# Hybrid encoder block on eight cores: tiles normed three ahead, x2 stored through ScalarE's queue, loads reordered, both table products on GpSimd

## The diff under test

- Projection: ScalarE and VectorE norm tile i + 3 in iteration i, not i + 2, and three tiles before the loop.
- Attention: GpSimd makes both products of each part, into two pairs of buffers (`pa2`, `pb2`); VectorE only adds. GpSimd begins when the transposes of u are through. The load of `wgc[2]` goes between GpSimd's products at b = 13; only `wgc[3]` is left behind the last score.
- Gates: the first gates use banks 0, 1, 2, 3, 6, 7 and then 0 to 3; ScalarE takes two sigmoids ahead of `trig(0)` and `trig(1)`, not six; VectorE makes `frac(0)` and `frac(1)` ahead of its wait for the last table store.
- Merge: x2 is stored through ScalarE's queue, a block's four tiles behind the sigmoids of the next block's `glu`; SyncE keeps the loads. `glu(1)` comes ahead of TensorE's wait for w_out; SyncE waits for w_out ahead of `load_sg(1)` and the x tiles 2 and 3. The loads of feed-forward weights are issued a block later.
- Offsets of the gate weights, of `sgo[0]`, and of the feed-forward weights in SBUF move; w_down becomes six views.

```
--- before.py
+++ after.py
@@ -115,6 +115,7 @@
         es_r = [view(po + 32 + i * 32, [8], F32) for i in range(2)]; po += 96
+        rc = [view(po + i * 16, [4], F32) for i in range(2)]; po += 32
         assert po <= XS_OFF
@@ -168,7 +169,6 @@
         ao = [view(R4 + 6144 + i * 1024, [512]) for i in range(2)]
-        rc = [view(R4 + 8224 + i * 16, [4], F32) for i in range(2)]
 
@@ -189,18 +189,18 @@
         BB1, BB2 = B1t, B2t
-        stage = [view(R4 + 8448 + i * 8192, [2, 2048]) for i in range(2)]
+        stage = [view(R4 + 8192 + i * 8192, [2, 2048]) for i in range(2)]
         raw = [view(R4 + 24832 + i * 2048, [2, 2, 256]) for i in range(2)]
-        pa = view(R4 + 28928, [2, 16, 16], F32)
+        pa2 = [view(o, [2, 16, 16], F32) for o in (R4 + 28928, R2 + 50432)]
         pb2 = [view(R4 + 30976 + i * 2048, [2, 16, 16], F32) for i in range(2)]
...
 
-        wgc = [view(XS_OFF, [8, 512]), view(XS_OFF + 8192, [8, 512]), view(R2 + 24576, [8, 512]), view(R2 + 32768, [8, 512])]
+        wgc = [view(XS_OFF, [8, 512]), view(XS_OFF + 8192, [8, 512]), view(R2 + 16384, [8, 512]), view(R2 + 32768, [8, 512])]
         hTg = [view(R2 + i * 8192, [8, 512]) for i in range(2)]
-        sgo = [view(R2 + 16384 + i * 24576, [8, 512]) for i in range(2)]
+        sgo = [view(R2 + 24576 + i * 16384, [8, 512]) for i in range(2)]
         AB = [view(R2 + 49152 + i * 4096, [2, 2, 256], F32) for i in range(2)]
@@ -215,7 +215,7 @@
         sgl = [view(R4 + 32768 + i * 1024, [512]) for i in range(4)]
-        wab = view(R2 + 24576, [4, 1024])
+        wab = view(R2 + 16384, [4, 1024])
         wsb = view(R2 + 32768, [4, 1024])
@@ -230,9 +230,9 @@
         freed = view(R1, [8, NM, MB])
-        wfg = [view(R1 + 73728, [8, 512])] + [freed[:, :, 2 * c] for c in range(4)] + [view(R1 + 65536, [8, 256])]
-        wfu = [view(R1 + 81920, [8, 512])] + [freed[:, :, 2 * c + 1] for c in range(4)] + [view(R1 + 69632, [8, 256])]
-        wfd = view(R1 + 90112, [NMF, 1024])
+        wfg = [view(R2 + 8192, [8, 512])] + [freed[:, :, 2 * c] for c in range(4)] + [view(R1 + 65536, [8, 256])]
+        wfu = [view(R2 + 24576, [8, 512])] + [freed[:, :, 2 * c + 1] for c in range(4)] + [view(R1 + 69632, [8, 256])]
+        wfd = [view(R2 + o, [w, 1024]) for o, (_, w) in zip((16384, 32768, 40960, 49152, 57344, 65536), CH)]
         W2 = R1 + 135168
@@ -368,7 +368,7 @@
             if q < 10:
-                return bank((0, 1, 2, 3, 2, 3, 6, 7, 0, 1)[q])
+                return bank((0, 1, 2, 3, 6, 7, 0, 1, 2, 3)[q])
             return bank(2 + q % 2 if q < 116 else 2 + (q - 116) % 6)
@@ -576,12 +576,12 @@
                 PE.wait_ge(kev_done, 16)
-            elif 6 <= q < 8:
+            elif 4 <= q < 6:
                 PE.wait_ge(wev_done, 96)
...
                 PE.wait_ge(mod_done, 64)
-            elif q >= 4:
-                PE.wait_ge(sg_done, (3, 4, 0, 0, 1, 2, 5, 6)[q - 4] if q < 12 else q - 1 if q < 122 else q - 5)
+            elif q >= 6:
+                PE.wait_ge(sg_done, q - 5 if q < 10 or q >= 122 else q - 1)
             for k in range(8):
@@ -721,10 +721,11 @@
             pe_branch(0)
-            PE.wait_ge(wout_in, 16)
             for n in range(NM):
...
                     pe_glu(n + 1)
+                if n == 0:
+                    PE.wait_ge(wout_in, 16)
                 for sub in range(4):
@@ -773,7 +774,7 @@
                             ins = PE.matmul(bank(4 + half), lhsT=aT[:, mo, sub * 128:(sub + 1) * 128],
-                                            rhs=wfd[:, mo, half * 512:(half + 1) * 512], start=mo == 0, stop=mo == NMF - 1)
+                                            rhs=wfd[mo // 4][:, mo % 4, half * 512:(half + 1) * 512], start=mo == 0, stop=mo == NMF - 1)
                         ins.then_inc(fd_done, 1)
@@ -824,11 +825,11 @@
 
-            norm_act(0)
-            norm_act(1)
+            for t in range(3):
+                norm_act(t)
             for i in range(NT):
-                if i + 2 < NT:
-                    norm_act(i + 2)
+                if i + 3 < NT:
+                    norm_act(i + 3)
                 if i == 9:
@@ -925,11 +926,11 @@
             A.wait_ge(pv_done, 64)
-            for q in range(6):
+            for q in range(2):
                 sig(q)
...
                 trig(g)
-            for q in range(6, gates_before(0)):
+            for q in range(2, gates_before(0)):
                 sig(q)
@@ -954,6 +955,11 @@
         def act_merge():
+            def store_x2(n):
+                for i in range(4 * n, 4 * n + 4):
+                    A.wait_ge(x2_done, 2 * (i + 1))
+                    A.dma_start(out=x2_d[i * 128:(i + 1) * 128, :], in_=xr4[i % 4]).then_inc(x2_out[i % 4], 16)
+
             A.wait_ge(gs_done, 64)
@@ -963,6 +969,9 @@
                     act_square_n((q - 27) // 2 + 1)
+                if q >= 4 and q % 4 == 3:
+                    store_x2(q // 4 - 1)
+            store_x2(NM - 1)
 
@@ -1148,6 +1157,7 @@
             norm_dve(1)
+            norm_dve(2)
             for i in range(NT):
@@ -1171,8 +1181,8 @@
                     evac(i + 1)
-                if i + 2 < NT:
-                    norm_dve(i + 2)
+                if i + 3 < NT:
+                    norm_dve(i + 3)
                 rope(i)
@@ -1228,24 +1238,19 @@
 
-            def product(b, p):
-                n = 4 * b + p
-                ka, ca, _, _, _ = table_part(b, p)
-                if n >= 1:
-                    DV.wait_ge(tab_done, n)
-                tt(pa, ka, ca, ALU.mult).then_inc(pa_done, 1)
-
             def total(b, p):
...
                 DV.wait_ge(pb_done, n + 1)
+                if n >= 1:
+                    DV.wait_ge(tab_done, n)
                 if b >= 2 and p == 0:
...
                     DV.wait_ge(tab_out[b % 2], 16 * (b // 2))
-                tt(dst.rearrange("p g (s h) -> p g s h", s=16), pa, pb2[n % 2], ALU.add).then_inc(tab_done, 1)
+                tt(dst.rearrange("p g (s h) -> p g s h", s=16), pa2[n % 2], pb2[n % 2], ALU.add).then_inc(tab_done, 1)
 
@@ -1272,13 +1277,10 @@
             for p in range(2):
-                product(0, p)
                 total(0, p)
...
                     attnT_evac((it - 3) // 2)
-                if it + 2 < len(its):
-                    product((it + 2) // 4, (it + 2) % 4)
                 recip(it)
@@ -1331,12 +1333,12 @@
 
-            DV.wait_ge(tab_out[1], 128)
             DV.wait_ge(wt_done, 96)
...
             frac(1)
+            DV.wait_ge(tab_out[1], 128)
             DV.wait_ge(kp14_out, 144)
@@ -1470,17 +1472,21 @@
             PL.wait_ge(tab_ready, 1)
+            PL.wait_ge(utr_done, 16)
             for b in range(16):
+                if b == 13:
+                    PL.wait_ge(score_done, scores_through(47))
+                    load_w(win_d[:, 2304:2816], wgc[2], wg_in[2])
                 for p in range(4):
                     n = 4 * b + p
-                    _, _, kb_, cb, _ = table_part(b, p)
+                    ka, ca, kb_, cb, _ = table_part(b, p)
                     if n >= 2:
                         PL.wait_ge(tab_done, n - 1)
+                    PL.tensor_tensor(out=pa2[n % 2], in0=ka, in1=ca, op=ALU.mult).then_inc(pa_done, 1)
                     PL.tensor_tensor(out=pb2[n % 2], in0=kb_, in1=cb, op=ALU.mult).then_inc(pb_done, 1)
...
             PL.wait_ge(score_done, len(score_no))
-            for c in range(2, 4):
-                load_w(win_d[:, 1280 + c * 512:1792 + c * 512], wgc[c], wg_in[c])
+            load_w(win_d[:, 2816:3328], wgc[3], wg_in[3])
             store_k(PL, 14, kp14_out)
@@ -1542,6 +1548,7 @@
                     load_gu(0, 0)
+                if n == 4:
                     load_gu(0, 1)
@@ -1552,9 +1559,12 @@
                         rms(32 + j, sqn_done, rmn_done, rsn_done, j + 1)
-                PL.wait_ge(br_done, 16 * (n + 1))
-                load_gu(1 + n // 2, n % 2)
-
+                if n >= 1:
+                    PL.wait_ge(br_done, 16 * n)
+                    load_gu(1 + (n - 1) // 2, (n - 1) % 2)
+
+            PL.wait_ge(br_done, 128)
+            load_gu(4, 1)
             PL.wait_ge(mg_done, 64)
@@ -1563,7 +1573,7 @@
                         PL.wait_ge(x2_out[k], 16 * 8)
-                PL.dma_start(out=wfd[:, m0:m0 + w, :],
+                PL.dma_start(out=wfd[c],
                              in_=wfd_d[m0 * 128:(m0 + w) * 128, :].rearrange("(m p) c -> p m c", p=128)).then_inc(wfd_in[c], 16)
@@ -1674,10 +1684,6 @@
 
-            def store_x2(i):
-                SP.wait_ge(x2_done, 2 * (i + 1))
-                SP.dma_start(out=x2_d[i * 128:(i + 1) * 128, :], in_=xr4[i % 4]).then_inc(x2_out[i % 4], 16)
-
             SP.wait_ge(O_done, 32)
@@ -1685,6 +1691,7 @@
             load_xm(1)
+            SP.wait_ge(wout_in, 16)
             load_sg(1)
@@ -1697,11 +1704,9 @@
                     load_n(3)
-                for sub in range(4):
-                    i = 4 * n + sub
-                    store_x2(i)
-                    if i + 4 < NT:
```

(4 more changed lines are left out.)

## The program it belongs to

```
h = rmsnorm(x, norm1_g)                                   # x: (8, 4096, 1024) float32
q, k, v, u, g_attn, g_ssm = split(h @ w_in)               # 512 | 128 | 128 | 512 | 1024 | 1024 columns
q, k = partial_rope(q), partial_rope(k)
attn = windowed_gqa(q, k, v, sink)                        # |i-j| <= 128, 8 heads on 2 key heads, head 64
ssm  = bidirectional_s5(u, lambda, log_dt, b, c, d)       # 32 groups of 16 channels, 64 complex states, both directions
ssm  = gelu(ssm) * sigmoid(gelu(ssm) @ w_glu)
merged = sigmoid(g_attn) * (attn @ w_attn_branch) + sigmoid(g_ssm) * (ssm @ w_ssm_branch)
x  = x + merged @ w_out
h2 = rmsnorm(x, norm2_g)
x  = x + (silu(h2 @ w_ffn_gate) * (h2 @ w_ffn_up)) @ w_ffn_down      # 2816 wide
y  = rmsnorm(x, norm_f_g)
```

## The kernel as it stood

| | us |
|---|---|
| median of 3 runs | 1970.05 (1967.57 to 2224.62) |
| profiled execution, its own time | 1964.98 |
| its span on core 6, the slowest (the others 1954.8 to 1962.9) | 1963.9 |
| TensorE (PE) busy | 1824.8 (93%) |
| VectorE (DVE) busy | 939.5 (48%) |
| ScalarE (ACT) busy | 680.5 (35%) |
| GpSimd (POOL) busy | 385.6 (20%) |
| moved by DMA | 223.76 MB |

### Its profile

How to read it: one execution, slowest core, us unless ns; L and a number is a source line. 1 busy time by engine, 2 the same in 40 slices (tenths; PEclk the granted TensorE clock), 3 DMA queues, 4 the chain that set the end, 5 groups by cost and what they waited for, 6 DMA issues and landing times.

```text
span 1963.9 us, 30845 instructions; the slowest of 8 cores (1954.8 to 1963.9 us)
## 1 busy us (share of the span) xinstructions
PE 1824.8 (93%) x10344; PEld 919.8 (47%) x10344; DVE 939.5 (48%) x1491; ACT 680.5 (35%) x1178; POOL 385.6 (20%) x417
## 2 busy tenths in 40 slices
PE   6999888789998997999879999999999999999998
PEld 3666455435555543444334444444444444444443
DVE  4786699838778823645452232232322323232212
ACT  3644588748777840000102122121212212121111
POOL 2001343335445422423331000000000000000000
PEclk9999899999999998999999999999999999999999
DMA  9433332484444459887779120210202011020201
GB/s 226 156 126 111 83 112 91 148 179 159 139 146 145 143 139 246 194 231 227 203 202 214 34 80 33 76 54 33 86 16 92 33 69 61 33 86 11 86 1 54
DMA packets 99083, 223.76 MB, mean 114 GB/s; under 512 B 22392, under 2 KB 57780, under 8 KB 92212
## 3 DMA queue, kind: packets, MB, share of 16 engines
q1 hardware_dynamic: 65620, 169.85, 26.2%
q0 software_dynamic: 24768, 28.88, 10.1%
q10 hardware_dynamic: 8544, 23.07, 3.3%
HBM read 174.07 MB, written 76.01 MB: 127 GB/s over the span
## 4 chain that ended last, share of the span: by engine, by line
PE 65%; DMA 16%; DVE 8%; issue 6%; ACT 3%; SPq 1%; DVEq 0%; ACTq 0%; POOL 0%; POOLq 0%
PE psum L775 15%; PE psum L756 15%; PE psum L761 15%; DMA x2s<-arena 10%; PE psum L586 9%; DVE arena L1214 3%; PE psum L426 2%; DMA arena<-w_out 1%; DMA tabs<-arena 1%; PE psum L603 1%; PE psum L398 1%; DMA arena<-x 1%; PE psum L711 1%; ACT arena L312 1%; PE psum L697 1%
## 5 line engine op out<-in xcount | busy, mean ns | idle before, releaser
L756 PE MATMUL psum<-arena 128*128 128x512 bf16 x1408 | 334.1, 380 | 8.1 <-DVE arena L1386 7.5
L761 PE MATMUL psum<-arena 128*128 128x512 bf16 x1408 | 332.6, 379 | 0.0
L1422 DVE TENSOR_TENSOR arena<-psum,arena 128x512 bf16<-128x512 f32 x176 | 121.7, 691 | 426.8 <-PE psum L761 410.5
L775 PE MATMUL psum<-arena 128*128 128x512 bf16 x1408 | 305.2, 379 | 0.0
L586 PE MATMUL psum<-arena 128*128 128x512 bf16 x1024 | 237.7, 385 | 25.7 <-ACT arena L914 23.3
L983 ACT ACTIVATE arena<-psum 128x512 f32<-128x512 f32 x176 | 104.8, 596 | 447.4 <-PE psum L756 445.6
L756 PEld LDWEIGHTS psum<-arena 128*128 128x128 bf16 x1408 | 136.8, 98 | 169.0 <-issue 10.7
L761 PEld LDWEIGHTS psum<-arena 128*128 128x128 bf16 x1408 | 137.8, 98 | 166.3 <-issue 0.3
L775 PEld LDWEIGHTS psum<-arena 128*128 128x128 bf16 x1408 | 137.8, 98 | 166.1
L1534 POOL TENSOR_SCALAR arena<-arena 128x1 f32<-128x1 f32 x64 | 12.3, 192 | 865.2 <-ACT arena L991 538.0
L586 PEld LDWEIGHTS psum<-arena 128*128 128x128 bf16 x1024 | 99.1, 99 | 142.1 <-issue 38.9
(11 more groups left out here) (144 smaller groups left out, 2312.5 us busy)
## 6 DMA issues: line engine op xcount, KB each, us to landing
arena<-x SPq DMA_DIRECT2D x64, 512.0 KB, 5.0
arena<-x2s SPq DMA_DIRECT2D x64, 512.0 KB, 4.4
tabs<-arena SPq DMA_DIRECT2D x16, 1024.0 KB, 4.1
arena<-tabs SPq DMA_DIRECT2D x32, 512.0 KB
sgs<-arena ACTq DMA_DIRECT2D x16, 1024.0 KB, 5.2
arena<-sgs SPq DMA_DIRECT2D x16, 1024.0 KB, 9.7
x2s<-arena SPq DMA_DIRECT2D x32, 512.0 KB, 8.1
y<-arena SPq DMA_DIRECT2D x32, 512.0 KB, 2.6
```

What stands on the lines that cost most here:

```text
L756: ins = PE.matmul(bank(mo % 2), lhsT=wfg[mo // 4][:, k, ms], rhs=hh[:, k, :], start=k == 0, stop=k == 7)
L761: ins = PE.matmul(bank(2 + mo % 2), lhsT=wfu[mo // 4][:, k, ms], rhs=hh[:, k, :], start=k == 0, stop=k == 7)
L775: ins = PE.matmul(bank(4 + half), lhsT=aT[:, mo, sub * 128:(sub + 1) * 128], rhs=wfd[:, mo, half * 512:(half + 1) * 512], start=mo == 0, s ...
L1422: DV.tensor_tensor(out=aT[:, mo, :], in0=bank(2 + mo % 2), in1=sgf[mo % 2], op=ALU.mult).then_inc(aT_done, 1)
```

## Forecast, written ahead of the run

VectorE was taken to set the attention's pace, with waits behind it and in the merge, and TensorE to fill feed-forward. Terms 2 + 7 + 8 + 12 + 23 - 2 = 50 us off 1970 gave 1920, range 1902 to 1946.

## Timing with the edit

Faster: a run takes 2.6% less time than it did.

The kernel after took 1917.54 us, the median of 4 runs (1913.63 to 1921.68); the kernel before, on the same chip, 1968.22 us. In some executions the cores of a die ran at a lower granted clock than the others (the kernel before once took 2224.62 us so), and all figures from here on leave these out. The ratio is 0.974, with a 95% interval of 0.971 to 0.977. I had forecast 1920 in a range of 1902 to 1946. The profiled execution took 1920.51 us; its span is 1919.0 us on core 6, the core that ends last, as in the kernel before.

The account below looks back on a forecast made before the run.

Parts of the forecast that it names:

- Norms three ahead: First stage: TensorE's later transposes go some 3 us earlier, 1 lost at the start; net 2 us gained.
- Products: Attention: with both products on GpSimd, it becomes the bound at 2.59 us a step against 2.70; 7 us gained.
- The first rival: Attention: the memory port is held for the full instruction, 2.80 us a step, 6 lost; 1933 us, chance 0.13.
- The third rival: Attention: total doesn't get in between two GpSimd products, 4.0 us a step; 2009 us, chance 0.04 (milder form 1955, 0.05).
- Behind the attention: Gap before the first state product: 12 gates run through, 10 us earlier, 2 left for the second table; 8 us gained.
- a sign by which I had called myself wrong: Behind the attention: the forecast is wrong if the table loads hold the second state product; no size given.
- Merge start: Start of the merge: `glu(1)` ahead of the w_out wait and loads issued behind its landing; 12 us gained.
- Late x tiles: Start of the merge: x tiles 2 and 3 are late next; put at nothing, 2 or 3 us if the cover is gone.
- Stores: Merge: x2 stores on ScalarE's queue end the waits for x, 25 us less 2 for new waits; 23 gained.
- The second rival: Merge: bound by transfers, not by order; 1937 us, or 1945 if all waits stay; chance 0.15.
- Feed-forward: Start of feed-forward: same chain of last store, landing and load, with more weights in flight; 2 us lost.

Follow-up runs that it names:

- tab_first: Kernel after, with the second and third table loaded ahead of SyncE's last small stores of k, not behind the last table store; 0.974 of the kernel before, profiled 1911.2 us.
- sp_block: Kernel after, with x2 stores back on SyncE's queue, a block's four stores first, then four loads; 0.976 of the kernel before, profiled 1918.4 us.

## Looking back

### Why the prediction came out, step by step

The sum was right and the mechanisms mostly so; some of its terms were off and met in the total, which is luck. Predicted, and measured as before minus after on the mean of the cores:

- **Norms three ahead**: 2; the undoing says 0.9. Later on the transposes now wait for `evac` instead, as the waits of the first stage show.
- **Products**: 7; measured 9.3 less 1.2 at the start. The step was mis-sized twice. I took 2.08 us for two products from a group of two records; their starts are 1.02 apart, so two cost about 2.04. I took 0.51 for the sharing, and it is 0.45: 2.48, not 2.59. And I took 2.70 for the old step, where 2.66 was the step and the rest the wait for a table store. 63 steps, each shorter by 0.17 or 0.18, are 11.0 us. That wait I left out: it grew from 3.9 us on the mean of the cores to 7.0, and gave back 1.6 of the 11.0, as the loop catches up behind it. It grew because the store (core 6: issued at 334.93, landed by 349.50; before, 343.79 and 357.95) takes as long to land behind 2 MB of loads, while the loop needs its buffer sooner. The first rival, a lock for the full instruction, would have made 2.80. The Trainium skill (SBUF — State Buffer, Who interferes with whom) has the engine that comes second blocked for the whole instruction of the first. The rows show that one waits for the other, but what GpSimd pays is 0.45 us for a total that takes 0.69 alone (349.50). The third rival didn't happen: VectorE's total slips in between two products.
- **Behind the attention**: 8; measured 10.2 less 1.5 in the scan, 8.7 (the scan alone moves by more than that 1.5). The gap of 24.9 is the one I wrote. The 2 us left for the second table are there as waits of 2.9 to 3.9 us on three cores; on core 6, which ends last, with a second one of 3.32, they cost most of what was gained. So a sign by which I had called myself wrong, table loads that hold the second state product, did come on those three. The forecast named the landing of the last table store as the reason, and that is what came last. But the nine small stores of k in the same queue, which it did not see, end only about 0.3 us before it: to have the load leave sooner both must go from ahead of it, as in tab_first.
- **Merge start**: 12; measured 11.9, 9.6 of it from the loads. **Late x tiles**: this step failed. I put the cover at nothing and "2 or 3 us if the cover is gone". It is gone: 2.4 us on the mean, 6.1 on the core that ends last. Part of it comes back: the three cores with the long merge have the shortest rest (932.8 to 933.2 us, the others 933.8 to 939.6).
- **Stores**: 23; measured 18.0 with that loss, 20.4 without it (253.0 - 232.6), 25.1 by undoing. The 25 us behind the term were read from core 6, whose merge took 256.6 us (772.97 to 1029.6); the mean of the cores had 253.0, and with 232.6 without a wait no more than 20.4 were there. The second rival (bound by transfers) is refuted by sp_block: a DMA share of 0.94 in its merge (last row of this document), and behind the first block VectorE doesn't wait for x. That the old order costs 7 us more in the new kernel than it did in the old one is not explained.
- **Feed-forward**: 2 lost; measured 1.3 gained, hardly more than this stage moves between kernels (933.7 to 935.8). The chain from the last store is the same. "TensorE hardly felt it" was read from core 6 and holds for it and two others. On core 2 of the kernel after, ScalarE waits 10.71 us for the x2 tile, the next Silu stands behind that, and TensorE behind the Silu:

```profile
987.90 1.06 ACT L983 ACTIVATE arena<-arena 128x1024 bf16<-128x1024 f32 x1 [10.71 <-DMA arena<-x2s]
...
989.68 3.57 PE L757 MATMUL psum<-arena 128*128 128x512 bf16 x8 [4.61 <-ACT arena L992]
```

TensorE's waits for ScalarE there are 1.3 to 4.6 us on five cores (2.0 on the mean of eight), and were 1.9 to 4.6 on five before (2.5). It is an open loss of both kernels, and no run takes it away.

Sum of the terms: 48.8 us on the mean of the cores against 50. That it fits to 1.2 us is luck: the stores gave 5 less than their term and the feed-forward part 3 more. The slowest core's span gained 44.9, the median of the times 50.7 (1968.22 - 1917.54).

### What to carry to other kernels

In one queue that alternates between a store and a load that waits for its landing, each pair takes a landing; issue the stores of a block together and the loads behind them before giving them a second queue. When an engine is bound, count starts and not durations in its order of time, and take one-time waits out of the step; and before you move work away from it, add up what the engine that gets the work will then need, with its instructions at the length that they have beside the other engine. And read a stage on all cores: the core that ends last is the one on which the rare waits fell, and it tells of those and not of the change.

### What the runs showed of the hardware that I had not expected

Small stores can hold the queue that issues them for long: the nine of k took SyncE 10.52 + 0.82 us here, where the same nine take 5.63 + 0.46 at 327.24 in the same queue, so a load behind them could not have left sooner, even without a wait of its own. A total of VectorE that runs against GpSimd's products takes 1.26 us on average instead of 0.69, and costs GpSimd 0.45. And the DMA engines of core 6 carried a share of 0.94 for 235 us of the merge of sp_block, with a single wait of VectorE for x, 3.85 us at its start (up to 754.98):

```profile
745.00:980.00 235.00, 228.31 (x1060) 103.02 (x1079) 136.34 (x208) 18.69 (x32) 87.40 (x78) 1.00 0.94 246
```
